# Norm parameters in one landing, spread by TensorE; one more weight slot; sums in two banks; the first units in halves

## The chip, the cores and the metric

The kernel runs on the 8 cores of one Trainium2 chip (two dies of four cores). Every core computes 64 of the 512 output rows from its own copy of the inputs, and no core waits for another. The metric is the device time in microseconds of the slowest core. Engines: PE is TensorE, DVE is VectorE, ACT is ScalarE, POOL is GpSimd, SP is SyncE, which here only issues transfers (DMAs).

## The reference

One decoder layer on x (512 x 1024, float32). One input projection feeds three mixers: 6 heads of forgetting attention ("fox"), 6 heads of block-sparse attention ("moba"), and a 256-channel recurrent block. Their outputs are RMS-normalised by heads of 64 and go through one output projection. Then two layer norms and a gated feed-forward:

```python
proj = jnp.einsum('bsd,dn->bsn', x, w_in[l])
fq, fk, fv, ff, mq, mk, mv, lx, lg = jnp.split(proj, IN_SPLITS, axis=-1)
y_fox  = fox_attention(heads(fq), heads(fk), heads(fv), log_sigmoid(ff + b_fgate))
y_moba = moba_attention(heads(mq), heads(mk), heads(mv))     # own block of 256 + past blocks
xc     = conv_b + sum(xp[:, j:j + S] * conv_w[j] for j in range(4))   # on lx, causal
r, i   = sigmoid(xg @ w_r + b_r), sigmoid(xg @ w_i + b_i)
h      = scan of  h = a*h + sqrt(1 - a*a)*(i*xc),   a = exp(8 * r * log_sigmoid(lam))
y      = headwise_rmsnorm(concat(y_fox, y_moba, gelu(lg) * h), out_norm_g)
x   = layer_norm(ALPHA * x + y @ w_out, ln1_g, ln1_b)
hid = silu(x @ w_ffn_gate) * (x @ w_ffn_up)
x   = layer_norm(ALPHA * x + hid @ w_ffn_down, ln2_g, ln2_b)
```

## The kernel before

**Units.** All weights and x arrive as units of up to 512 KB (128 partitions x 1024 floats). SP issues them in the order of the list `units`: X 0, VM 0, X 1, VM 1, X 2, LX 0, X 3, LX 1, then VM 2 and 3, K 0, QG 0 to 7, K 1 to 5, VF 0 to 3, O 0 to 7 (output projection), and then for each of six feed-forward tiles the gate-up units (GU) with the down units (DN) of the tile before. X is x transposed, VM and VF are the value weights of the two attentions (VM with the forget gate), LX the recurrent block, K the keys, QG queries and gelu gate. A planner gives each unit a landing place: `RAW` = 17 slots at first, and more (`raw_late`, `raw_more`, `raw_parts`, `raw_last`, `raw_early`) as earlier tensors are done with. `load` waits until the place is free, so the order of the units and the moment at which each place is released set when a transfer starts.

**Split products.** x, LX, K, VM and VF are used as a high part, rounded by ACT (`high` L535, `x_high` L543), and a low part, the remainder, from DVE (`low` L391, `x_low` L727; for VF POOL). Each product takes three matmuls: high x high, high x low, low x high. QG, O, GU and DN are used in plain float32 as they land.

**Order on each engine.** It is written out by hand. PE begins with 38 transposes of the identity into a spare bank (`warm_up`), then the products of VM 0 and 1 (`first_values`, L1038), 48 recurrence columns (`lru_columns`, L1013 to L1015), VM 2 (`values`, L1074 to L1076), the gates 0 and 1 (L1173), which need the convolution of both channel tiles, VM 3, gates 2 and 3, then keys, queries and attention, pair by pair. DVE, behind the low parts of the opening's units, makes the decay polynomial in `lam`, the first convolution (L762, L766), the low part of K 0, and the second convolution. The causal mask of the attention is the tile `kmask`; `masked` counts the six pairs for which it has been used.

**Mixing product.** `mix(n)` multiplies y tile n with O unit n; `rows_times` (L1089) puts the two halves of the 1024 output columns on partitions 0 to 63 and 64 to 127 of one PSUM bank (`B_ROWS`), 512 columns each. `residual` (L1167) adds ALPHA times x to it as a matmul with a scaled identity. The fox values: ACT and DVE copy `vf` out of PSUM (L575, L796), and `probs_times_values` (L1145) uses it.

**Layer norm.** DVE takes bn_stats of the 512 columns (L950), ACT and DVE exchange the halves' statistics between the two groups of 64 partitions, then mean and variance (L954), (sum - mean) * g (L962), and * rstd + b (L976). Parameters g and b lie in SBUF in `gb`, spread over 64 partitions each by the transfer itself: `load_norm` issues four transfers per layer norm. While DVE is at it, PE does 24 transposes of the identity. The second layer norm first makes z = ALPHA * x + sums on DVE (L948).

**Feed-forward.** For each tile PE does `gate_and_up` (L1270, 256 columns per matmul), `turn_gu` (transposes, L1279) and `down` (`rows_times`, 512 columns).

## Time and profile before

| | us |
|---|---|
| median of the two runs | 209.47 |
| the two runs | 198.94 and 220.0 |
| profiled execution, time | 199.77 |
| profiled execution, span of the slowest core (7) | 198.0 |
| spans of the cores | 195.4 to 198.0 |
| granted clock of TensorE, mean, by core | 0.988 to 0.995 |

The profile is of one execution, and its lines are of its slowest core unless a core is named. A span runs from the first to the last instruction; 1.8 us of the execution's time lie outside it. Of the two runs one is more than 10% above the other and above the profiled execution, with which the other agrees.

### The profile page before, as it was taken

Reading aid. Unit: us, or ns where it says so; the run is one execution under the profiler, and the core shown is the slowest. Engines: PE = TensorE matmul, PEld = TensorE weight load, DVE = VectorE, ACT = ScalarE, POOL = GpSimd, SP = SyncE. Lnnn points to the kernel's source line nnn. Section 1 sums busy time; section 2 is a strip of 40 time slices with the busy share of each in tenths; the row PEclk is TensorE's granted clock in tenths of the full one; section 3 lists DMA queues with packets and bytes.
Section 4 is the critical chain, followed back from the end, with each engine's and each line's share of the span. In section 5 each row is a group of like instructions: output and inputs, shape, how many; then the busy total and the mean of one; then the engine's idle time right before and its main releaser. Section 6 shows DMA issues by size and latency. Waiting matters only on the chain.

```text
span 198.0 us, 2804 instructions; the slowest of 8 cores (195.4 to 198.0 us)
## 1 busy us (share of the span) xinstructions
PE 188.0 (95%) x1105; PEld 133.9 (68%) x1105; DVE 78.6 (40%) x167; ACT 62.1 (31%) x114; POOL 15.6 (8%) x27
## 2 busy tenths in 40 slices
PE   6998999999999999999999999999999999999960
PEld 6997889875378888887999855656646455564410
DVE  0447997078849782552730122511010101001135
ACT  2456423369497355353421113420000000000121
POOL 7700000000000023312300000000000000000000
PEclk9999999999999999999999999999999999999997
DMA  5899999998799999903649899999999999999801
GB/s 148 255 299 304 353 328 331 360 323 263 240 305 304 321 299 315 333 25 98 223 132 281 264 353 330 351 341 339 343 350 306 295 335 314 261 355 330 351 0 53
DMA packets 16348, 55.00 MB, mean 278 GB/s; under 512 B 2000, under 2 KB 2256, under 8 KB 16336
## 3 DMA queue, kind: packets, MB, share of 16 engines
q1 hardware_dynamic: 16336, 54.84, 85.3%
q8 instruction: 8, 0.13, 0.3%
q14 instruction: 4, 0.03, 0.1%
HBM read 54.57 MB, written 0.26 MB: 277 GB/s over the span
## 4 chain that ended last, share of the span: by engine, by line
PE 85%; DMA 7%; DVE 4%; SPq 1%; ACT 1%; issue 1%; DVEq 0%
PE psum L1270 20%; PE psum L1089 17%; PE psum L1013 8%; PE psum L1014 8%; PE psum L1015 7%; DMA raw<-in_w_lx 7%; PE psum L1074 4%; PE psum L1075 4%; PE psum L1076 4%; PE psum L1145 3%; PE psum L1173 2%; PE psum L1279 2%; PE psum L1133 1%; SPq L450 1%; PE psum L1106 1%; DVE stats_all L950 1%
## 5 line engine op out<-in xcount | busy, mean ns | idle before, releaser
L1013 PE MATMUL psum<-x_hi,w_hi 128*128 128x512 f32 x64 | 26.7, 417 | 1.0 <-DVE w_lo L391 1.0
L1014 PE MATMUL psum<-x_lo,w_hi 128*128 128x512 f32 x64 | 25.4, 397 | 0.0
L1015 PE MATMUL psum<-x_hi,w_lo 128*128 128x512 f32 x64 | 25.2, 394 | 0.0
L1270 PE MATMUL psum<-raw,x_t 128*64 128x256 f32 x168 | 19.7, 382 | 0.0
L703 ACT ACTIVATE silu<-psum 128x256 f32<-128x256 f32 (+1 forms) x6 | 2.2, 366 | 53.7 <-PE psum L1279 53.7
L391 DVE TENSOR_TENSOR w_lo<-raw,w_hi 128x1024 fp32r<-128x1024 f32 (+1 forms) x12 | 13.8, 1159 | 9.1 <-ACT w_hi L535 8.9
L535 ACT ACTIVATE w_hi<-raw 128x1024 fp32r<-128x1024 f32 (+2 forms) x16 | 15.2, 950 | 6.1 <-DMA raw<-in_w_k 2.9
L1074 PE MATMUL psum<-w_hi,x_hi 128*128 128x384 f32 (+1 forms) x48 | 16.7, 349 | 0.0
L1270 PEld LDWEIGHTS psum<-raw,x_t 128*64 128x64 f32 x168 | 11.6, 137 | 6.9 <-issue 1.6
L1076 PE MATMUL psum<-w_hi,x_lo 128*128 128x384 f32 (+1 forms) x48 | 16.3, 339 | 0.0
L1075 PE MATMUL psum<-w_lo,x_hi 128*128 128x384 f32 (+1 forms) x48 | 16.3, 339 | 0.0
L1013 PEld LDWEIGHTS psum<-x_hi,w_hi 128*128 128x128 f32 x64 | 12.0, 188 | 4.7 <-issue 2.3
L391 POOL TENSOR_TENSOR w_lo<-raw,w_hi 128x768 fp32r<-128x768 f32 x4 | 8.4, 2111 | 81.6 <-ACT w_hi L535 81.6
L986 DVE COPY gu_rows<-psum 128x512 f32<-128x512 f32 (+1 forms) x6 | 3.9, 648 | 26.6 <-PE psum L1270 26.6
L1015 PEld LDWEIGHTS psum<-x_hi,w_lo 128*128 128x128 f32 x64 | 12.0, 188 | 2.9
L1014 PEld LDWEIGHTS psum<-x_lo,w_hi 128*128 128x128 f32 x64 | 12.1, 188 | 2.5 <-issue 0.2
L994 DVE TENSOR_TENSOR hid<-psum,silu 128x256 f32<-128x256 f32 (+1 forms) x6 | 2.4, 403 | 25.8 <-ACT silu L703 25.8
L1023 PE MATMUL psum<-ident 128*128 128x128 f32 x62 | 10.1, 341 | 1.9 <-POOL ident L496 1.9
L1023 PEld LDWEIGHTS psum<-ident 128*128 128x128 f32 x62 | 9.7, 182 | 2.8 <-POOL ident L496 1.9
L786 DVE CUSTOM_DVE_ANT_0 prob<-psum,kmask 128x512 f32<-128x512 f32 x6 | 4.2, 692 | 13.0 <-PE psum L1108 12.9
L1074 PEld LDWEIGHTS psum<-w_hi,x_hi 128*128 128x128 f32 x48 | 9.0, 188 | 0.4 <-issue 0.2
L1075 PEld LDWEIGHTS psum<-w_lo,x_hi 128*128 128x128 f32 x48 | 9.0, 188 | 0.4 <-issue 0.2
(176 smaller groups left out, 275.7 us busy)
## 6 DMA issues: line engine op xcount, KB each, us to landing
raw<-in_w_gu SPq DMA_DIRECT2D x21, 512.0 KB, 17.2
raw<-in_w_qg SPq DMA_DIRECT2D x8, 512.0 KB, 16.6
raw<-in_w_o SPq DMA_DIRECT2D x8, 512.0 KB, 8.4
raw_late<-in_w_gu SPq DMA_DIRECT2D x7, 512.0 KB, 9.6
raw_more<-in_w_dn SPq DMA_DIRECT2D x7, 512.0 KB, 17.5
raw<-in_w_k SPq DMA_DIRECT2D x6, 512.0 KB, 17.2
raw_parts<-in_w_dn SPq DMA_DIRECT2D x6, 512.0 KB, 16.5
raw_last<-in_w_gu SPq DMA_DIRECT2D x6, 512.0 KB, 16.1
```

Source lines behind the costliest of these rows:

```text
L391: engine.tensor_tensor(part(w_lo, w), raw_of(split[w]), f32(part(w_hi, w)), ALU.subtract)\
L535: nc.scalar.activation(part(w_hi, w), raw_of(split[w]), ACT.Copy).then_inc(w_hi_done, 1)
L1013: nc.tensor.matmul(dst, part(w_hi, w)[:, at], x_hi[:, c, :], start=c == 0, stop=False)
L1014: nc.tensor.matmul(dst, part(w_hi, w)[:, at], x_lo[:, c, :], start=False, stop=False)
L1015: last = nc.tensor.matmul(dst, part(w_lo, w)[:, at], x_hi[:, c, :], start=False, stop=c == DC - 1)
L1023: nc.tensor.transpose(psum[:, B_T, 0:P], ident[:, :], ident[:, :])
L1074: nc.tensor.matmul(dst, x_hi[:, c, rows], part(w_hi, w)[:, at], start=c == 0, stop=False)
L1075: nc.tensor.matmul(dst, x_hi[:, c, rows], part(w_lo, w)[:, at], start=False, stop=False)
L1076: last = nc.tensor.matmul(dst, x_lo[:, c, rows], part(w_hi, w)[:, at], start=False, stop=c == DC - 1)
L1089: last = nc.tensor.matmul(psum[rows_of(h), bank, :], rows, halves[:, h], start=first, stop=last_one)
L1145: last = nc.tensor.matmul(psum[:, B_PV[p], 0:P], v[:, j, cols], pt_of(p)[:, j, :], start=j == 0, stop=j == ST - 1)
L1270: last = nc.tensor.matmul(psum[rows_of(h), B_GU + t % 2, side * FB:(side + 1) * FB], x1_t[:, c, :], tile[:, at:at + FB], start=c == 0, sto ...
```

## The change

- **Opening.** X 0 and VM 0 come in two transfers each: first halves of both, then second halves; ACT and DVE round and subtract by halves, and PE's first twelve value products need the first halves only. LX 0 moves up in front of X 2. The warm-up has 30 transposes for 38.
- **One more landing place:** `RAW` is 18.
- **Sums in two banks.** `rows_times` makes four matmuls of 256 columns into two banks where it made two of 512 into one. The last two mixing units and the last two down units are used for the first columns first, and `first_cols` lets DVE begin.
- **Residual** on DVE for both layer norms, in 256-column steps with bn_stats behind each; `residual` and `alpha_ident` go, bn_aggr gets four groups instead of two.
- **Norm parameters.** Eight transfers of 2 x 512 floats, issued after DN 2 and after the last use of `kmask`, bring the four vectors into `kmask`, each twice. ACT makes a rounded copy, DVE two steps of 128 x 512 (high part in one pair of rows, remainder in the other), and PE spreads them with a matrix of ones (`sel`, 4 rows) over all partitions into PSUM (`spread_ln`, eight matmuls). The two `load_norm` groups go, with SP's wait for x1 ahead of the second. The 24 transposes in the first layer norm become three spreads, 4 transposes, a wait for the statistics, one spread, 10 transposes.

The core of the diff:

```diff
-    for t in range(LT):
-        units += [("X", 2 + t, x_t[2 + t], D), ("LX", t, w_lx[t], D)]
+    units += [("LX", 0, w_lx[0], D)] + [("X", i, x_t[i], D) for i in range(2, ST)]
+    units += [("LX", t, w_lx[t], D) for t in range(1, LT)]
...
-    RAW = 17
+    RAW = 18
...
-    B_GU, B_TR, B_ROWS = 3, 5, 0
-    B_X1 = (2, 1, 5, 6)
+    B_GU, B_TR = 3, 5
+    B_ROWS = (0, 1)
+    B_X1 = (5, 6, 5, 6)
+    B_LN = (4, 7, 2)
...
+    def ln_part(v, b):
+
+        if v < len(B_LN):
+            return psum[:, B_LN[v], half_cols(b)]
+        return psum[:, B_ROWS[b], FB:2 * FB]
...
-        def load_norm(n):
-            for i in range(2):
-                for b in range(2):
-                    sp.dma_start(gb[rows_of(b), i, :], ln_d[2 * n + i, b].partition_broadcast(ROWS)).then_inc(gb_in, 16)
-
-        for u in loads:
+        x_0, v_0 = units[0], units[1]
+        first = [(u, *halves_of(raw_of(u)), *halves_of(u[2])) for u in (x_0, v_0)]
+        for (u, dst, _, src, _), landed in zip(first, (x_half_in, v_half_in)):
+            sp.dma_start(dst, src).then_inc(landed, 16)
+        for u, _, dst, _, src in first:
+            sp.dma_start(dst, src).then_inc(raw_in[place[u[:2]]], 16)
+        for u in loads[2:]:
...
-            elif u[:2] == ("GU", 0):
-
-                load_norm(0)
-            elif u[:2] == ("DN", 15):
-                sp.wait_ge(x1_done, ST)
-                load_norm(1)
+            elif u[:2] == ("DN", 2):
+
+                sp.wait_ge(masked, PAIRS)
+                for v in range(NLN):
+                    for r in range(2):
+                        at = LN_AT * v + 2 * r
+                        sp.dma_start(kmask[at:at + 2, :], ln_d[v]).then_inc(ln_in, 16)
...
+        act.wait_ge(ln_in, 16 * 2 * NLN)
+        nc.scalar.activation(ln_hi[:, :], kmask[:, :], ACT.Copy).then_inc(ln_hi_done, 1)
...
+        dve.wait_ge(ln_hi_done, 1)
+        step(nc.vector.tensor_scalar(kmask[:, :], kmask[:, :], ln_whole[:, 0:1], None, ALU.mult))
+        settled()
+        nc.vector.scalar_tensor_tensor(ln_rows[:, :], f32(ln_hi[:, :]), ln_sign[:, 0:1], kmask[:, :], ALU.mult, ALU.add)\
+            .then_inc(ln_parts, 1)
...
         def stats(n):
 
-            dve.wait_ge(unit_used, number[(("O", YT - 1), ("DN", F // P - 1))[n]] + 1)
-            if n == 1:
-                step(nc.vector.scalar_tensor_tensor(z[:, :], x_res[:, :], ALPHA, psum[:, B_ROWS, :], ALU.mult, ALU.add))
+            for b in range(2):
+                if b == 0:
+                    dve.wait_ge(first_cols, n + 1)
+                else:
+                    dve.wait_ge(unit_used, number[(("O", YT - 1), ("DN", F // P - 1))[n]] + 1)
+                cols = half_cols(b)
+                step(nc.vector.scalar_tensor_tensor(z[:, cols], x_res[:, cols], ALPHA, psum[:, B_ROWS[b], 0:FB],
+                                                    ALU.mult, ALU.add))
                 settled()
-            nc.vector.bn_stats(stats_all[:, 0, :], sums_of(n)).then_inc(half_stats, 1)
+                ins = nc.vector.bn_stats(stats_all[:, b, :], z[:, cols])
+                if b == 0:
+                    step(ins)
+                else:
+                    ins.then_inc(half_stats, 1)
+            settled()
             dve.wait_ge(half_stats, n + 1)
-            nc.vector.tensor_copy(stats_all[ROWS:, 1, :], stats_all[0:ROWS, 0, :]).then_inc(halves_met, 1)
+            nc.vector.tensor_copy(stats_all[ROWS:, 2:4, :], stats_all[0:ROWS, 0:2, :]).then_inc(halves_met, 1)
             dve.wait_ge(halves_met, 2 * (n + 1))
             nc.vector.bn_aggr(mv[:, :], stats_all[:, :, :].rearrange("p b k -> p (b k)")).then_inc(var_done, 1)
...
-        def warm_up(n):
+        def warm_up(n, bank):
 
 
             for _ in range(n):
-                nc.tensor.transpose(psum[:, B_T, 0:P], ident[:, :], ident[:, :])
+                nc.tensor.transpose(psum[:, bank, 0:P], ident[:, :], ident[:, :])
+
+        def spread_ln(v):
+
+            for b in range(2):
+                last = nc.tensor.matmul(ln_part(v, b), sel[LN_AT * v:LN_AT * v + 4, :],
+                                        ln_rows[LN_AT * v:LN_AT * v + 4, half_cols(b)], start=True, stop=True)
+            last.then_inc(ln_spread, 1)
...
+            for j in range(2):
+                first_half = i == 0 and j == 0
+                if first_half:
+                    pe.wait_ge(x_half_hi, 1)
+                    pe.wait_ge(v_half_hi, 1)
+                else:
+                    pe.wait_ge(x_hi_done, i + 1)
+                    pe.wait_ge(w_hi_done, w + 1)
+                product(x_hi, w_hi, j, True, False)
+                if first_half:
+                    pe.wait_ge(x_half_lo, 1)
+                else:
+                    pe.wait_ge(x_lo_done, i + 1)
+                product(x_lo, w_hi, j, False, False)
+                if first_half:
+                    pe.wait_ge(v_half_lo, 1)
+                else:
+                    ready("VM", i)
+                last = product(x_hi, w_lo, j, False, True)
+            last.then_inc(unit_used, 1)
...
+        def rows_times(kind, n, rows, first, last_one, bs=range(2)):
+
+            halves = landed(kind, n).rearrange("p (h b c) -> p h b c", h=2, b=2)
+            for b in bs:
+                for h in range(2):
+                    last = nc.tensor.matmul(psum[rows_of(h), B_ROWS[b], 0:FB], rows, halves[:, h, b], start=first,
+                                            stop=last_one)
+            if 1 in bs:
+                last.then_inc(unit_used, 1)
+            elif last_one:
+                last.then_inc(first_cols, 1)
...
-        warm_up(38)
+        warm_up(30, B_T)
...
         mix(4)
-        residual()
         mean_square(6)
         mix(5)
-        mix(6)
-        mix(7)
+        for b in range(2):
+            mix(6, [b])
+            mix(7, [b])
...
-        warm_up(24)
+        pe.wait_ge(ln_parts, 1)
+        for v in range(NLN - 1):
+            spread_ln(v)
+        warm_up(4, B_X1[0])
+        pe.wait_ge(half_stats, 1)
+        spread_ln(NLN - 1)
+        warm_up(10, B_X1[0])
...
-        down(TILES - 1, dn_range(TILES - 1))
+        for b in range(2):
+            down(TILES - 1, dn_range(TILES - 1), [b])
```

On PE at the start of the program, before; `ident` is the identity, the rows of L1038 are the products of VM 0 and VM 1:

```order
1 L1023 MATMUL psum<-ident 128x128 x38
2 L1038 MATMUL psum<-w_hi,x_hi 128x390 x8
3 L1038 MATMUL psum<-w_hi,x_lo 128x390 x8
4 L1038 MATMUL psum<-w_lo,x_hi 128x390 x8
5 L1038 MATMUL psum<-w_hi,x_hi 128x390 x8
```

and now, on the same engine at the same place:

```order
1 L1102 MATMUL psum<-ident 128x128 x30
2 L1123 MATMUL psum<-w_hi,x_hi 128x390 x4
3 L1123 MATMUL psum<-w_hi,x_lo 128x390 x4
4 L1123 MATMUL psum<-w_lo,x_hi 128x390 x4
5 L1123 MATMUL psum<-w_hi,x_hi 128x390 x4
```

Eight transposes are gone, and the products go by half units of x and weight.

On PE from the end of the fox values to the first transposes of x1, before (L1089 is the mixing product, L1145 the fox product, L1156 the mean squares, L1256 the transposes of x1):

```order
385 L1089 MATMUL psum<-raw,y 64x512 x6
386 L1145 MATMUL psum<-pts,vf 128x128 x8
387 L1089 MATMUL psum<-raw,y 64x512 x2
388 L1145 MATMUL psum<-pts,vf 128x128 x4
389 L1156 MATMUL psum<-norms,headmean 128x64 x2
390 L1089 MATMUL psum<-raw,y 64x512 x2
391 L1167 MATMUL psum<-x_res,alpha_ident 128x512
392 L1156 MATMUL psum<-norms,headmean 128x64
393 L1089 MATMUL psum<-raw,y 64x512 x6
394 L1023 MATMUL psum<-ident 128x128 x24
395 L1256 MATMUL psum<-ident,x_res 128x128 x2
```

and now (L1107 spreads the parameters):

```order
391 L1196 MATMUL psum<-raw,y 64x256 x12
392 L1256 MATMUL psum<-pts,vf 128x128 x8
393 L1196 MATMUL psum<-raw,y 64x256 x4
394 L1256 MATMUL psum<-pts,vf 128x128 x4
395 L1267 MATMUL psum<-norms,headmean 128x64 x2
396 L1196 MATMUL psum<-raw,y 64x256 x4
397 L1267 MATMUL psum<-norms,headmean 128x64
398 L1196 MATMUL psum<-raw,y 64x256 x12
399 L1107 MATMUL psum<-ln_rows,sel 128x256 x6
400 L1102 MATMUL psum<-ident 128x128 x4
401 L1107 MATMUL psum<-ln_rows,sel 128x256 x2
402 L1102 MATMUL psum<-ident 128x128 x10
```

The product with `alpha_ident` is gone from between the mixing products, and the transposes behind them have become spreads and 14 transposes.

On SP's queue from the restart of the feed-forward's transfers, before:

```order
24 L450 DMA raw_early<-in_w_gu 128x1024
25 L455 DMA gb<-in_ln 64x512 x4
26 L450 DMA raw<-in_w_gu 128x1024
27 L450 DMA raw_more<-in_w_gu 128x1024
28 L450 DMA raw_more<-in_w_dn 128x1024
29 L450 DMA raw_parts<-in_w_dn 128x1024 x2
30 L450 DMA raw_more<-in_w_dn 128x1024
```

and now:

```order
25 L479 DMA raw_early<-in_w_gu 128x1024
26 L479 DMA raw<-in_w_gu 128x1024
27 L479 DMA raw_more<-in_w_dn 128x1024 x2
28 L479 DMA raw_parts<-in_w_dn 128x1024
29 L505 DMA kmask<-in_ln 2x512 x8
30 L479 DMA raw_parts<-in_w_dn 128x1024
```

With 18 slots every unit sits one place further on, so GU 15 is in before the value weights' places open; the parameters' eight transfers stand between DN 2 and DN 3.

## Rows read from the trace of the kernel before

**Rows 1.** Spans of the cores: us, mean granted TensorE clock.

```profile
core 0: 197.3 us, clock 0.995
...
core 7: 198.0 us, clock 0.994
```

**Rows 2.** The page's chain that ended last, shares of the span by engine.

```profile
PE 85%; DMA 7%; DVE 4%; SPq 1%; ACT 1%; issue 1%; DVEq 0%
```

**Rows 3.** Timeline of core 7, opening: start us, us, engine, line, what, [idle before <-releaser].

```profile
1.95 7.28 PE L1023 MATMUL psum<-ident 128*128 128x128 f32 x38 [1.95 <-POOL ident L496]
...
7.85 0.85 ACT L535 ACTIVATE w_hi<-raw 128x780 fp32r<-128x780 f32 x1 [0.98 <-DMA raw<-in_w_vm]
...
8.98 1.68 PE L1038 MATMUL psum<-w_hi,x_hi 128*128 128x390 f32 x8
...
18.76 0.47 PE L1013 MATMUL psum<-x_hi,w_hi 128*128 128x512 f32 x1 [0.95 <-DVE w_lo L391]
```

**Rows 4.** Timeline of core 7, second convolution and first gates.

```profile
30.86 0.55 DVE L762 TENSOR_SCALAR xc<-xb,par 128x512 f32<-128x512 f32 x1 [0.43 <-ACT xb L547]
31.45 2.33 DVE L766 SCALAR_TENSOR_TENSOR xc<-xb,par,xc 128x512 f32<-128x512 f32 x3
...
34.31 1.88 PE L1173 MATMUL psum<-xc,gate_w 128*128 128x512 f32 x4
```

**Rows 5.** Timeline of core 0, the same place.

```profile
21.59 0.86 ACT L535 ACTIVATE w_hi<-raw 128x780 fp32r<-128x780 f32 x1 [1.08 <-DMA raw<-in_w_vm]
...
30.38 0.54 DVE L762 TENSOR_SCALAR xc<-xb,par 128x512 f32<-128x512 f32 x1
...
33.33 1.13 PE L1173 MATMUL psum<-xc,gate_w 128*128 128x512 f32 x2 [0.29 <-DVE xc L766]
```

**Rows 6.** Timeline of core 7, from the residual product into the first layer norm.

```profile
121.38 1.12 PE L1167 MATMUL psum<-x_res,alpha_ident 128*128 128x512 f32 x2
...
122.61 2.80 PE L1089 MATMUL psum<-raw,y 128*64 128x512 f32 x12
...
125.33 2.84 PE L1023 MATMUL psum<-ident 128*128 128x128 f32 x24
125.52 0.70 DVE L950 BATCH_NORM_STATS2 stats_all<-psum 128x6 f32<-128x512 f32 x1 [1.81 <-PE psum L1089]
```

**Rows 7.** Windows of core 7: busy us by engine, PEclk, DMA share, GB/s.

```profile
5.00:10.00 5.00, 5.00 (x31) 5.00 (x31) 2.48 (x2) 2.38 (x3) 3.58 (x7) 1.00 0.89 258
...
165.00:170.00 5.00, 5.00 (x34) 2.27 (x32) 0.69 (x1) 0.00 (x0) 0.00 (x0) 1.00 0.97 320
170.00:175.00 5.00, 5.00 (x46) 3.08 (x44) 0.42 (x1) 0.39 (x1) 0.00 (x0) 1.00 0.96 237
```

**Rows 8.** DMA issues of core 7 in 99.9 to 100.6 us: KB, us to landing.

```profile
raw_parts<-in_w_dn SPq DMA_DIRECT2D x1, 512.0 KB, 10.2
```

**Rows 9.** Chain of core 7 in the feed-forward: start us, us, what.

```profile
159.23 1.73 PE psum L1270 x16
...
166.87 3.43 PE psum L1089 x16
```

**Rows 10.** Timeline of core 7, DVE in the tail.

```profile
191.29 0.69 DVE L948 SCALAR_TENSOR_TENSOR z<-x_res,psum 128x512 f32<-128x512 f32 x1 [2.99 <-PE psum L1089]
...
193.29 0.47 DVE L962 SCALAR_TENSOR_TENSOR z<-z,mv,gb 128x256 f32<-128x256 f32 x1
```

**Rows 11.** Chain of core 3 at its end.

```profile
171.52 17.66 DMA raw_more<-in_w_dn
189.18 0.04 issue
189.22 1.10 PE psum L1089 x4
```

**Rows 12.** Timeline of core 7, copies of the fox values and first fox product.

```profile
113.28 1.02 DVE L796 COPY vf<-psum 128x384 f32<-128x384 f32 x2 [10.65 <-PE psum L1076]
...
115.90 2.05 PE L1145 MATMUL psum<-pts,vf 128*128 128x128 f32 x16
```

**Rows 13.** Timeline of core 7, SP, first group of norm parameters.

```profile
91.29 2.50 SPq L455 DMA_DIRECT2D gb<-in_ln  x4
```

**Rows 14.** The tile `gb` of core 7 in 90 to 94 us.

```profile
DMA to landing us min/median/max: 5.3/5.5/6.3
```

More of the change, by code:

```diff
@@ L31 @@
 TILES = -(-F // WIDE)
+NLN = 4
+LN_AT = P // NLN
 VCOLS = DMOBA
@@ L128, in hymba_rows @@
     mixing.close()
+    spreading = ExitStack()
+    ln_rows = sb(spreading, "ln_rows", [P, BN], F32R)
+    spreading.close()
     x1_t = sb(common, "x1_t", [P, DC, ROWS])
@@ L821, in recur, with half_low @@
             step(nc.vector.tensor_tensor_scan(xb[:, t, 0:S], a_t[:, t, :], th[:, t, :], 0.0, ALU.mult, ALU.add))
[L823 to L828 removed]
+        def half_low(lo, u, hi, j):
+            return nc.vector.tensor_tensor(halves_of(lo)[j], halves_of(raw_of(u))[j], f32(halves_of(hi)[j]), ALU.subtract)
+        x_0, v_0 = units[0], units[1]
+        dve.wait_ge(x_half_hi, 1)
+        half_low(x_unit(x_lo, 0), x_0, x_unit(x_hi, 0), 0).then_inc(x_half_lo, 1)
+        dve.wait_ge(v_half_hi, 1)
+        half_low(part(w_lo, 0), v_0, part(w_hi, 0), 0).then_inc(v_half_lo, 1)
+        dve.wait_ge(x_hi_done, 1)
+        half_low(x_unit(x_lo, 0), x_0, x_unit(x_hi, 0), 1).then_inc(x_lo_done, 1)
+        dve.wait_ge(w_hi_done, 1)
+        half_low(part(w_lo, 0), v_0, part(w_hi, 0), 1).then_inc(w_lo_dve, 1)
+        x_low(1)
+        low("VM", 1)
+        low("LX", 0)
+        x_low(2)
+        x_low(3)
+        low("LX", 1)
         for i in range(ST):
@@ L1082, in landed, with own_times @@
             return raw_of(u)
-        def rows_times(kind, n, rows, bank, first, last_one):
-            tile = landed(kind, n)
-            halves = tile.rearrange("p (j h c) -> p h j c", h=2, c=P if kind == "QG" else BN)
+        def own_times(n, rows, bank, first, last_one):
+            tile = landed("QG", n)
+            halves = tile.rearrange("p (j h c) -> p h j c", h=2, c=P)
             for h in range(2):
@@ L1157, in mean_square, with mix @@
                 .then_inc(ms_mm, 1)
-        def mix(n):
+        def mix(n, bs=range(2)):
             if n == 0:
```

118 lines of the change are left out of this document (69 added, 49 removed).

## The prediction

> **What bounds the kernel now.** Read first the spans of the cores, then the page's chain, then the stretches where the chain leaves TensorE. The eight cores do the same work on their own rows, so the time is the slowest core's: core 7 with 198.0 us, core 0 close behind with 197.3 [rows 1]. TensorE holds 85% of the chain [rows 2]. So an edit counts only where TensorE waits (opening, first layer norm, tail) or where its own rows get fewer or more.
>
> Opening, core 7: the identity transposes keep TensorE busy from 1.95 us for 7.28 us, and the first value product starts at 8.98 us [rows 3]. Its data were there earlier: ScalarE rounded the weight unit at 7.85 us, for 0.85 us [rows 3]. After the 48 value products comes a gap: the first recurrence column starts at 18.76 us, 0.95 us of it waiting for VectorE's low part of that weight [rows 3].
>
> What to see next is who is nearly late behind TensorE. The gates need the convolution of both channel tiles on VectorE. On core 7 VectorE stood idle for only 0.43 us before the second convolution (30.86 us), which ends at 31.45 + 2.33 = 33.78 us, and the gates start at 34.31 us [rows 4]. On core 0 there was no idle time: VectorE began that convolution at 30.38 us straight after other work, TensorE waited 0.29 us for it, and the gates started at 33.33 us [rows 5]. That VectorE queue hangs on transfers: the rounding of the last value unit waited until 21.59 us for its landing [rows 5].
>
> **The change, part by part** (bold signs are what I add to a core's span).
>
> Opening. Eight of 38 warm-up transposes go. The 24 before the first layer norm took 2.84 us, 0.12 us each [rows 6]; the 38 averaged 0.19 us [rows 3], so the first of them ran slower, and the eight dropped at the end are of the fast kind: 8 x 0.12, some 0.9 us. With units of half size the first product could start before the rounding at 7.85 us now begins, so the shorter warm-up still sets the start: 8.98 - 0.9 = 8.1 us. The products run on without a gap (they take 9 us, and the units behind keep their places), and LX 0, now the fifth transfer instead of the sixth, should have its low part by about 16 us, so core 7's wait of 0.95 us goes too. TensorE is then 0.9 us early on an ordinary core and about 2.0 us early on core 7.
>
> But the next wait is in sight. Its VectorE queue (low parts of LX 1, VM 2, VM 3, the decay polynomial, first convolution, low part of K 0) hangs on landings that the change doesn't bring forward. On core 7 the second convolution can move up by its 0.43 us of idle time: end at 33.35, gates 0.05 us later at 33.4, a gain of 34.31 - 33.4 = 0.9 us of the 2.0. On core 0 it can't move: gain 0. From the gates on TensorE's rows are dense to the mixing product and the gain is kept.
>
> The halves also cost. X 0 and VM 0 (0.92 MB) come in rows of 2 KB and 1.6 KB instead of 4 and 3.1. In the stretch in which the old norm parameters came in 2 KB rows the queue moved 237 GB/s, against 320 just before [rows 7]; the opening moved 258 anyway [rows 7]. 0.92 MB at 237 instead of 258 is 0.3 us, at 237 instead of 320 1.0 us; a gain is excluded, since the bytes are the same. I take **+0.3**, nearest to the opening's own row, with ends 0 and +1.0. It delays everything that hangs on landings, so it adds to both cores' gates.
> Transfers overlap: one unit in mid-kernel took 10.2 us from issue to landing [rows 8], and 0.5 MB at 258 to 320 GB/s is 1.6 to 2 us, so some five are under way at once. The Trainium skill ("DMA: Bandwidth & Descriptors", the part on measured bandwidth) has a rule against splitting: batch transfers to 1 MiB or more, those under 64 KB being dominated by their descriptors; and its anatomy of one DMA gives, for GpSimd's path, a fixed part of about 2 us each. Paid in series that would be, as an estimate from this page, +4 us for the two added transfers; the overlap in the trace speaks against it.
>
> The residual. The product with alpha_ident is two records from 121.38 us, and the mixing products follow at 122.61 us with the small mean-square product (about 0.25 us) between [rows 6]. Removing it gives **-0.96** (bounds -0.8 and -1.1), if the last norm is ready: mean-square 6 then ends about 121.8, its Ln, Exp and norm took about 1.0 us, and mix(7) now starts at 123.1. It is ready by 0.2 us.
>
> Matmuls of 256 columns. Per 512 KB unit the down products took 3.43 us for 4 units, 0.858 us each, and gate-up, which already uses 256 columns, 1.73 us for 2, 0.865 us each [rows 9]. 22 down and 8 mixing units x 0.0075 = **+0.23** (ends 0 and twice that).
>
> First layer norm. Before, one bn_stats of 512 columns, 0.70 us from 125.52 us [rows 6]. Now four DVE steps of 256 columns, two of them under TensorE's second half (0.86 us). A 256-column step took 0.47 us against 0.69 for 512 [rows 10], so one is about 0.48 with its gap. The first two take 0.96 us from 0.09 us after the first half, ending 0.15 us after TensorE; the second two end at about +1.1 us, against +0.8 before: **+0.28** (ends +0.15 and +0.45). Reading the parameters from PSUM should cost nothing: the step that reads sums from PSUM takes 0.69 us for 512 columns, no more per column than the 0.47 us for 256 with all operands in SBUF [rows 10]. The spreading products and 14 transposes stand where 24 transposes stood and end before x1 is there. The last ten end some 0.6 us before x1 is there; TensorE idled 0.95 us before 18.76 us, and the product behind that gap took 0.47 us, no sign of a slower clock [rows 3].
>
> Tail. Before, 0.69 us from 191.29 us and then 0.70 us of full-width steps after TensorE ended [rows 6, 10]; now the same +1.1 us as above: **-0.37** (ends -0.2 and -0.5).
>
> Transfers later on. The eight parameter loads of 128 KB go, and one more slot lets one more unit land before the slots run out. That costs nothing and moves the end of the weight stream forward by some 3 us. On core 3 the last down unit landed only at 171.52 + 17.66 = 189.18 us and TensorE waited for it [rows 11], so this core gains about 0.6 us more; the cores that set the time had the data already.
>
> The new landing. SP waits for the last masking after DN 2, then issues eight 4 KB transfers; DN 3 and all later units queue behind that, covered by the 10.2 us that a unit lies in the queue [rows 8]. ScalarE waits for the landing ahead of its copies of vf; VectorE has two 512-column steps ahead of its own; behind the copies waits the first fox product. VectorE's copies started at 113.28 us and took 1.02, the product started at 115.90 us [rows 12]; 0.9 us earlier that is 112.4 and 115.0. SP needed 2.50 us for four parameter loads [rows 13], so eight take 5.0 us; DN 2 is issued where DN 1 was, about 100.5 - 0.9 us, at up to 1.3 us for the issue, so they run from 100.9 to 105.9, and the old ones, in a nearly empty queue, landed after 5.3 to 6.3 us [rows 14]: landing about 111.2. With 0.6 us of ScalarE and 1.3 of VectorE the copies start at 113.1, end at 114.1 and still meet 115.0. Cost **0**; the cover of 0.9 us is gone when the landing is later than 112.1.
>
> Sum. Common part: -0.96 + 0.23 + 0.28 - 0.37 = -0.82. Core 7: 198.0 - 0.9 + 0.3 - 0.8 = 196.6. Core 0: 197.3 + 0.3 - 0.8 = 196.8. The slowest is 196.8, down 1.2 from 198.0; the profiled execution took 199.77, so 198.6 us. The listed median, 209.47, lies midway between runs of 198.94 and 220.0; the profiled execution agrees with the lower, so I measure from the middle of these two, 199.4, which gives 198.2. I forecast **198.3 us**, a gain of half a per cent. A measurement of this kernel can tell about 2% from no change, that is 195.4 or 203.4.
>
> **Rivals.**
> The opening's gain arrives in full (15%). For it: landings differ from core to core, and on core 7 VectorE had time to spare [rows 4]. Then core 0 too gains 0.9 us and there is no transfer cost: 199.4 - 0.9 - 0.8 - 0.5 = 197.2 us. Against: core 0's rows.
> The small transfers slow the stream (10%). Mechanism: every transfer added holds up those behind it, here by 1.0 us at the start, and by the row-size price in full: 198.3 + 0.7 + 0.7 = 199.7 us. This is the skill's rule in its milder form ("DMA: Bandwidth & Descriptors").
> Slower: the norm parameters land late (10%). If they lie in the queue as long as a unit does, the last, issued about 105.9 us, lands 10.2 us later, at 116.1 [rows 8]. Then the fox product starts at 116.1 + 0.6 + 1.3 + 1.0 = 119.0 instead of 115.0: +4.0, or 202.3 us. It decides from a landing of 112.1 us on. For it: late in the stream a unit took 17.66 us [rows 11]. Against: the queue has only just restarted there.
> The halves do nothing (5%): the first product starts as before, because data or clock come later than 8.1 us; 199.4 - 0.8 + 0.3 = 198.9 us, inside the forecast's own range.
> The forecast itself holds 60%, with 197.3 to 199.3.
>
> **Range.** 196.4 to 200.6 holds the forecast and the first, second and fourth rivals with the bounds of their terms; the late landing is left out. Faster by over 2% needs 3 us more than the sum gives: 5%. Slower by over 2% needs the late landing at its worst: 5%. Within: 90%.
>
> **What would show it.** First value product near 8.1 us; no gap before the first column; gates on core 0 still near 33.3 to 33.6 and led by VectorE; no alpha product; vf copies right when TensorE ends the value products; first transposes of x1 about 3.2 us after the last mixing product; 1.1 us from the last down product to the copies of the statistics; no core waiting for the last down unit. Wrong would make me: ScalarE idle for ln at 112 us or later, VM 3 landing a microsecond earlier or later than now, or half-rate products after the shorter warm-up.

## The result, and the profile after

The changed kernel took 198.41 us (median of 27 runs), the kernel before 199.55 us (26 runs on the same chip). Ratio **0.9941**, 95% interval 0.9926 to 0.9956: a gain of 0.6%, 1.2 us, below what counts as faster. All ratios and mean spans leave out the executions that stand well above the others of their kernel, most of them near 220 us with less clock granted to some cores; one of the two runs behind the 209.47 us listed before was such. The profiled execution of the changed kernel took 197.73 us; its cores lie closer together than before, 194.4 to 195.6 us against 195.4 to 198.0 [rows 1].

Spans of the cores after:

```profile
core 0: 195.5 us, clock 0.994
...
core 6: 195.6 us, clock 0.993
core 7: 194.9 us, clock 0.992
```

**Opening.** Timeline of core 7 after, the counterpart of [rows 3] and [rows 4]:

```profile
1.95 6.09 PE L1102 MATMUL psum<-ident 128*128 128x128 f32 x30 [1.95 <-POOL ident L527]
7.79 0.96 PE L1123 MATMUL psum<-w_hi,x_hi 128*128 128x390 f32 x4
...
12.33 1.06 ACT L575 ACTIVATE w_hi<-raw 128x1024 fp32r<-128x1024 f32 x1 [0.98 <-DMA raw<-in_w_lx]
...
16.46 0.39 PE L1092 MATMUL psum<-x_hi,w_hi 128*128 128x512 f32 x1
...
20.48 0.85 ACT L575 ACTIVATE w_hi<-raw 128x780 fp32r<-128x780 f32 x1 [0.79 <-DMA raw<-in_w_vm]
...
29.83 2.33 DVE L817 SCALAR_TENSOR_TENSOR xc<-xb,par,xc 128x512 f32<-128x512 f32 x3
32.21 1.98 PE L1280 MATMUL psum<-xc,gate_w 128*128 128x512 f32 x4
```

and of core 0, the counterpart of [rows 5]:

```profile
6.81 0.95 PE L1123 MATMUL psum<-w_hi,x_hi 128*128 128x390 f32 x4
...
21.08 0.86 ACT L575 ACTIVATE w_hi<-raw 128x780 fp32r<-128x780 f32 x1 [0.93 <-DMA raw<-in_w_vm]
...
30.44 2.33 DVE L817 SCALAR_TENSOR_TENSOR xc<-xb,par,xc 128x512 f32<-128x512 f32 x3
...
32.82 1.98 PE L1280 MATMUL psum<-xc,gate_w 128*128 128x512 f32 x4 [0.99 <-DVE xc L817]
```

Core 7's first product came at 7.79 us (8.98 before), its first column at 16.46 (18.76) without a gap, its gates at 32.21 (34.31). Core 0's TensorE now waits 0.99 us for the convolution (0.29 before). On all eight cores the gates start 0.05 us behind the second convolution's end. Read core 0's chain from the rounding of the last value unit: 21.08 to 32.82 us is 11.74 us; before it was 21.59 to 33.33 [rows 5], the same 11.74. On that core VectorE's queue has not changed its length, only the moment at which that unit landed.

**From the mixing products to the end.** Timeline of core 6 after, the counterpart of [rows 6] and [rows 10]:

```profile
121.29 1.90 PE L1196 MATMUL psum<-raw,y 128*64 128x256 f32 x16
122.48 0.42 DVE L1017 SCALAR_TENSOR_TENSOR z<-x_res,psum 128x256 f32<-128x256 f32 x1 [1.00 <-PE psum L1196]
...
123.12 0.51 PE L1107 MATMUL psum<-ln_rows,sel 4*128 4x256 f32 x6
...
126.34 0.59 PE L1363 MATMUL psum<-ident,x_res 128*128 128x128 f32 x2 [0.41 <-DVE x_res L1053]
...
188.55 0.42 DVE L1017 SCALAR_TENSOR_TENSOR z<-x_res,psum 128x256 f32<-128x256 f32 x1 [2.15 <-PE psum L1196]
...
189.87 0.43 DVE L1020 BATCH_NORM_STATS2 stats_all<-z 128x6 f32<-128x256 f32 x1
190.32 0.21 ACT L737 ACTIVATE stats_all<-stats_all 64x12 f32<-64x12 f32 x1 [2.95 <-DVE stats_all L1020]
```

The transposes of x1 follow the end of mixing by 126.34 - 123.12 = 3.22 us; before it was 128.34 - 125.33 = 3.01 [rows 6]. Chain of core 6 in the feed-forward, against [rows 9]:

```profile
157.28 1.73 PE psum L1377 x16
...
164.92 3.45 PE psum L1196 x32
```

Twice the matmuls for four down units, 3.45 us for 3.43. Over all cores, gates to the first transposes of x1 took 94.0 us before and 93.4 after, from there to the end 69.6 to 69.9 before (core 3, which waited for data, left out) and 69.3 after. No core waits for the last down unit (the latest landed at 184.1 us, core 3's before at 189.18 [rows 11]; on average it lands 4.1 us earlier, where the prediction had some 3).

**The new landing**, core 6, against [rows 12]:

```profile
100.38 2.84 SPq L505 DMA_DIRECT2D kmask<-in_ln  x8
...
109.65 0.63 ACT L724 ACTIVATE k_hi<-kmask 128x512 fp32r<-128x512 f32 x1 [5.50 <-DMA kmask<-in_ln]
...
110.32 0.49 DVE L995 TENSOR_SCALAR kmask<-kmask,ln_whole 128x512 f32<-128x512 f32 x1 [8.99 <-ACT k_hi L724]
...
110.84 0.75 DVE L997 SCALAR_TENSOR_TENSOR ln_rows<-k_hi,ln_sign,kmask 128x512 fp32r<-128x512 f32 x1
...
111.89 1.02 DVE L847 COPY vf<-psum 128x384 f32<-128x384 f32 x2 [0.30 <-PE psum L1175]
...
114.52 2.05 PE L1256 MATMUL psum<-pts,vf 128*128 128x128 f32 x16
```

The parameters were there at 109.65 us, and the copies of `vf` started when TensorE released them.

### The profile page after: what moved, and what is told of

Same layout as the page of the kernel before. It is cut to its first block, busy times and chain, and to the rows that moved or that the text cites. A ratio compares the mean times of both kernels' runs of the same rounds, so it can differ in the third digit from the quotient of the medians.

```text
span 194.9 us, 3068 instructions; the slowest of 8 cores (194.4 to 195.6 us)
## 1 busy us (share of the span) xinstructions
PE 186.0 (95%) x1213; PEld 140.2 (72%) x1213; DVE 81.1 (42%) x176; ACT 63.4 (33%) x117; POOL 21.0 (11%) x45
## 4 chain that ended last, share of the span: by engine, by line
PE 78%; DVE 9%; DMA 6%; SPq 3%; issue 2%; ACT 1%; DVEq 0%
PE psum L1377 20%; PE psum L1196 13%; DMA raw<-in_w_vm 6%; PE psum L1092 6%; PE psum L1094 6%; PE psum L1093 6%; PE psum L1188 4%; PE psum L1175 4%; PE psum L1173 4%; PE psum L1174 4%; PE psum L1256 3%; SPq L479 2%; DVE xc L817 2%; PE psum L1280 2%; PE psum L1386 2%
## 5 line engine op out<-in xcount | busy, mean ns | idle before, releaser
L1377 PE MATMUL psum<-raw,x_t 128*64 128x256 f32 x176 | 20.6, 381 | 0.0
L1377 PEld LDWEIGHTS psum<-raw,x_t 128*64 128x64 f32 x176 | 12.3, 137 | 6.4 <-issue 0.3
L420 DVE TENSOR_TENSOR w_lo<-raw,w_hi 128x1024 fp32r<-128x1024 f32 (+1 forms) x11 | 12.8, 1161 | 9.7 <-ACT w_hi L575 9.6
L575 ACT ACTIVATE w_hi<-raw 128x1024 fp32r<-128x1024 f32 (+2 forms) x15 | 14.4, 958 | 7.1 <-DMA raw<-in_w_k 4.0
L1173 PE MATMUL psum<-w_hi,x_hi 128*128 128x384 f32 (+1 forms) x48 | 16.7, 347 | 0.0
L1102 PE MATMUL psum<-ident 128*128 128x128 f32 x44 | 8.1, 358 | 1.9 <-POOL ident L527 1.9
L1175 PEld LDWEIGHTS psum<-w_hi,x_lo 128*128 128x128 f32 x48 | 9.0, 188 | 0.0
## 6 DMA issues: line engine op xcount, KB each, us to landing
raw<-in_w_qg SPq DMA_DIRECT2D x8, 512.0 KB, 16.4
raw_late<-in_w_gu SPq DMA_DIRECT2D x6, 512.0 KB, 11.1
```

The lines of the kernel that those rows point to most:

```text
L420: engine.tensor_tensor(part(w_lo, w), raw_of(split[w]), f32(part(w_hi, w)), ALU.subtract)\
L575: nc.scalar.activation(part(w_hi, w), raw_of(split[w]), ACT.Copy).then_inc(w_hi_done, 1)
L1102: nc.tensor.transpose(psum[:, bank, 0:P], ident[:, :], ident[:, :])
L1173: nc.tensor.matmul(dst, x_hi[:, c, rows], part(w_hi, w)[:, at], start=c == 0, stop=False)
L1175: last = nc.tensor.matmul(dst, x_lo[:, c, rows], part(w_hi, w)[:, at], start=False, stop=c == DC - 1)
L1377: last = nc.tensor.matmul(psum[rows_of(h), B_GU + t % 2, side * FB:(side + 1) * FB], x1_t[:, c, :], tile[:, at:at + FB], start=c == 0, sto ...
```

## The experiments

Three sets, each on another chip, each timed beside the kernel before on that chip. The chip of set A granted less clock. "Mean span" is the mean over all eight cores and the executions compared, less that of the kernel before in the same set; it is steadier than the time, which is the slowest core's.

| run | set | ratio to before, 95% | mean span, us |
|---|---|---|---|
| e1_opening_only | A (clock 0.94) | 0.9946, 0.992 to 0.9972 | -0.49 |
| e2_all_but_opening | A | 0.9894, 0.9855 to 0.9933 | -2.07 |
| e3_warm38 | A | 0.9876, 0.984 to 0.9913 | -2.19 |
| e4_conv_first | A | 0.9844, 0.9814 to 0.9873 | -3.18 |
| e9_after_again | B (0.993) | 0.9934, 0.9916 to 0.9952 | -1.25 |
| e4b_conv_first | B | 0.9893, 0.987 to 0.9917 | -2.03 |
| e5_extra_product | B | 1.0002, 0.9983 to 1.002 | -0.41 |
| e10_cols_before | B | 1.0007, 0.9988 to 1.0026 | +0.16 |
| e6_ln_late | C (0.993) | 1.0223, 1.0176 to 1.0271 | +2.48 |
| e8_no_first_cols | C | 1.0005, 0.997 to 1.0039 | +0.43 |
| e11_conv_warm24 | C | 0.9868, 0.9824 to 0.9912 | -2.10 |
| e1b_opening_only | C | 1.0026, 0.9985 to 1.0068 | +0.15 |

e9 is the changed kernel itself. On sets A and C it was not run, so a comparison with it there is one over two chips.

### The two halves of the change: e1, e2, and e1 again

e1 is the kernel before with the new opening; e2 is the changed kernel with the old one. The core of e1's edit (e2's is its reverse):

```diff
+        for (u, dst, _, src, _), landed in zip(first, (x_half_in, v_half_in)):
+            sp.dma_start(dst, src).then_inc(landed, 16)
...
-        warm_up(38)
+        warm_up(30)
```

> The kernel before with the change's opening alone (halves, LX 0 moved up, 30 transposes). My theory, that VectorE's work behind the landings of the last value units sets the gates, gives a small gain: the gates move from 31.8 to 34.3 us across cores to some 32 to 33, TensorE waits for VectorE there, and the time falls by 0.2 to 0.6 us (ratio 0.997 to 0.999). The rival, that an earlier first product is worth its full earliness, gives 1.5 us or more (ratio 0.992).

> The changed kernel with the old opening (whole units, LX 0 behind X 2, 38 transposes). The residual, the two banks, the steps by halves, the parameters and the slot are in. My theory gives most of the gain here: 0.8 to 1.1 us faster than before (ratio 0.995), gates where they were before. The rival that the gain comes from the opening gives no gain here (ratio 0.999 to 1.0).

> The kernel before with only the opening of the change (halves, LX 0 ahead of X 2, 30 warm-up transposes), the same as in e1, on whichever chip this is. Theory of the prediction (gates bound by VectorE, core 7 gains 0.6 us net, core 0 loses 0.3): 0.4 us below the kernel before, ratio 0.998. What the changed kernel's trace says (slowest gates at 33.0 instead of 34.3 us): 1.0 us or more off the slowest core of such an execution, but the other executions of the kernel before need not have a core at 34.3; ratio 0.996 to 0.997. The rest of the change (residual, narrower steps, layer norms) is then the other 0.3% of the 0.6%.

On set A the opening gave 0.5%, on set C nothing that can be told (-0.15% to +0.7%). The mean span agrees: -0.49 us, of which 0.3 is clock by the reckoning below, and +0.15 us. What the opening does is better read from the gates. Their mean start over the cores was 32.9 us in the trace of before and 32.8 in e10's, whose opening is the old one; 32.5 in the traces of the changed kernel, of e9 and of e5. On set A it was 33.5 in e2, with the old opening, and 32.8 in e1. The traces of set C have only the new one, and there the gates stand at 32.8 (e6), 33.0 (e8) and 33.1 us (e1b), with the last value unit rounded at 20.9 to 21.4 us on average. So the opening gives 0.3 to 0.4 us on an average core of the first chip and of set B, about as much as the landings differ between chips, and a gain on set C is not shown. The rest of the change gives the remainder of the 1.25 us of e9.

e2's 2.07 us on set A is more than any sum of its parts, and most of the excess is the clock there. Windows of core 2, e1 (us, busy of PE, PEld, DVE, ACT, POOL, PEclk, DMA share, GB/s):

```profile
145.00:160.00 15.00, 15.00 (x94) 7.56 (x92) 1.81 (x3) 0.38 (x1) 0.00 (x0) 0.82 1.00 315
165.00:180.00 15.00, 15.00 (x99) 7.81 (x97) 1.54 (x3) 0.61 (x2) 0.00 (x0) 0.82 1.02 327
190.00:195.00 5.00, 5.00 (x29) 2.26 (x30) 0.85 (x2) 0.52 (x2) 0.00 (x0) 0.81 0.00 0
```

and of the same core, e2:

```profile
170.00:180.00 10.00, 10.00 (x78) 6.07 (x76) 0.42 (x1) 0.38 (x1) 0.00 (x0) 0.81 1.02 342
185.00:195.00 10.00, 10.00 (x90) 6.26 (x88) 1.14 (x3) 1.95 (x3) 0.00 (x0) 1.00 0.00 0
```

There the granted clock falls to 0.81 in spells, three in the feed-forward of e1's core 2 and two in e2's. Why one fewer is open. Span times (1 - clock), averaged, is 11.9 us for the kernel before and 10.4 for e2: 1.5 of the 2.07 us.

### The warm-up and VectorE's order: e3, e4, e4 again, e11

e3 is the changed kernel with the long warm-up.

```diff
-        warm_up(30, B_T)
+        warm_up(38, B_T)
```

> The changed kernel with 38 warm-up transposes again. My theory: the first value product starts 0.9 us later (7.4 to 8.7 us), the gates start within 0.2 us of the changed kernel's, and the time is the same (ratio to before 0.994). The rival, TensorE's own start counts: 0.9 us slower than the changed kernel (ratio 0.998).

First products came at 7.4 to 9.0 us, gates at 32.0 to 34.4. On four cores (0, 4, 6 and 7) the gates come 0.3 to 0.6 us behind the convolution's end, so TensorE is the later one again, and on the other four VectorE still is: eight transposes more use up what the early start gave. That is 0.5 us later on average than in e1, where 0.2 was expected. The time can't be told from e2's.

e4 is the changed kernel with both convolutions ahead of the low part of K 0.

```diff
+        conv(0)
+        conv(1)
+        low("K", 0)
...
-        conv(0)
-        low("K", 0)
-        conv(1)
```

The new lines stand ahead of the decay polynomial, the old ones behind it.

> The changed kernel with VectorE's decay polynomial and the low part of K 0 moved behind the second convolution, into 6 us in which VectorE was idle. My theory: VectorE is at the second convolution in time, the gates start when TensorE is there, about 31.7 us, 1.1 us earlier on most cores; some of it may be taken back where ScalarE waits for K 1 and K 2, so 0.6 to 1.1 us faster than the changed kernel (ratio to before 0.989 to 0.991). The rival, the gates wait for something else (the gate weights, the recurrence copies): no gain, ratio 0.994.

> The changed kernel with both convolutions ahead of the low part of K 0 on VectorE, the same as in e4, this time beside the changed kernel. Theory: in the changed kernel the gates wait for VectorE on every core, so moving the convolutions up by the low part's 1.35 us brings the gates forward by 0.7 to 1.0 us until TensorE's own 15.45 us from first column to gates is the bound; the whole kernel gains the same 0.7 to 1.0 us, some 0.4% more than the changed kernel. Rival (the low part of K 0, now later, is waited for by the keys that follow the gates): the gain at the gates is given back at the first key product and the time is that of the changed kernel within 0.1 us.

Timeline of core 1, e4b:

```profile
29.33 2.32 DVE L817 SCALAR_TENSOR_TENSOR xc<-xb,par,xc 128x512 f32<-128x512 f32 x3
31.57 1.22 DVE L420 TENSOR_TENSOR w_lo<-raw,w_hi 128x1024 fp32r<-128x1024 f32 x1
...
32.19 1.02 PE L1280 MATMUL psum<-xc,gate_w 128*128 128x512 f32 x2
```

The convolution ends 0.54 us before the gates, which now follow TensorE's own products. Mean span -0.78 us against e9, within what was expected, and nearly nothing was given back: from the gates to x1 it took 93.3 us, in the changed kernel 93.4 (core 3 alone took 0.4 us more than the others). The expectation named the low part of K 0 alone; the edit moves the polynomial behind the convolutions too, so this run doesn't say which of the two gave it. This version stands below both kernels: 0.9893 of the one before, where the changed kernel has 0.9934, and the two intervals just touch. It is still less than the 2% that count as faster. e4 on set A points the same way: mean span -3.18 us, where e3, with the old order and eight transposes more, had -2.19.

e11 adds a shorter warm-up to e4.

```diff
-        warm_up(30, B_T)
+        warm_up(24, B_T)
```

> The kernel of e4 (both convolutions ahead of the low part of K 0) with 24 warm-up transposes for 30. In e4's traces the cores whose first transposes run at the slower pace for longest start the first product at 7.9 us and the first column at 16.7 us, the others at 6.6 to 7.0 and 16.2 us, these waiting for the rounding of VM 1. Theory: the slow cores lose up to 6 transposes of 0.12 to 0.23 us and are then bound by that rounding too; the slowest gates come 0.3 to 0.5 us earlier, and the time is 0.2 to 0.4 us below e4b. Rival (the slower pace of TensorE's start ends with time, not with the number of transposes): the first products run at that pace instead, as many us are given back, and the time is that of e4b. Third: the parameters' landing takes the bound once the gates are early, which eats the gain on the cores where it lands last.

Timeline of core 1, e11:

```profile
1.95 5.38 PE L1102 MATMUL psum<-ident 128*128 128x128 f32 x24 [1.95 <-POOL ident L527]
6.98 1.28 PE L1123 MATMUL psum<-w_hi,x_hi 128*128 128x390 f32 x4
8.09 0.88 PE L1123 MATMUL psum<-w_hi,x_lo 128*128 128x390 f32 x4
...
10.32 0.95 PE L1123 MATMUL psum<-w_hi,x_hi 128*128 128x390 f32 x4 [0.62 <-ACT w_hi L640]
...
17.31 0.39 PE L1092 MATMUL psum<-x_hi,w_hi 128*128 128x512 f32 x1
```

The product starts at 6.98 us, its first four matmuls take 1.28 us where the next four take 0.88 (the slower pace has moved into them), and the rounding of the next half is waited for. The first column came at 16.7 us on average, in e4b at 16.4. Mean span -2.10 us, e4b on its chip -2.03: nothing that can be told. The second theory (the slow pace is a matter of time) and the wait for data hold, the first does not. The third does not show: the first fox product began 3.9 us or more behind ScalarE's copy of the parameters on every core, where it can follow after 2.98 us (e6 below).

### The residual: e5

```diff
+        pe.wait_ge(x_own_in, 16)
+        nc.tensor.matmul(psum[:, B_X1[0], :], headmean[:, :], x_res[:, :], start=True, stop=True)
```

> The changed kernel with one product of 128 x 512 added where the scaled identity stood (a product of a constant matrix with the residual rows into a free bank, its result unused). It prices the term of -0.96 us by putting its like back. Theory: TensorE's rows are dense there and nothing waits for a later norm, so all of it is on the path: the mixing products start 0.95 us later and the time is 0.9 to 1.0 us (0.5%) above the changed kernel, about that of the kernel before. Rival (TensorE would wait there for the last norm anyway): under 0.3 us above the changed kernel, and the changed kernel's gain comes from elsewhere.

Timeline of core 6, e5:

```profile
120.18 1.13 PE L1356 MATMUL psum<-x_res,headmean 128*128 128x512 f32 x2
121.14 0.33 PE L1267 MATMUL psum<-norms,headmean 128*128 128x64 f32 x2
```

On every core the last mixing product starts 9.14 to 9.15 us behind the first fox product, in the changed kernel 8.28: **0.87 us**, all of it on the path. Mean span +0.84 us against e9. The theory holds.

### Narrow products: e10

```diff
+            if kind != "QG" and not first and not last_one:
+                for b in range(2):
+                    for h in range(2):
+                        last = nc.tensor.matmul(psum[rows_of(h), bank, b * FB:(b + 1) * FB], rows,
...
```

> The kernel before with 6 of its 8 mixing units and 20 of its 22 down units in four products of 256 columns instead of two of 512, in the same bank, all else unchanged. Theory of the sum (0.0075 us a unit, what lies between the unit costs of down and gate-up): +0.2 us, ratio 1.001 against the kernel before, on any chip. Rival, for the larger gain of the kernels with narrow products on the chip with spells of lower clock: there the narrow products shorten the time at granted clock 0.81 by 1.5 us or more, and this kernel stands 0.7% below the kernel before; its mean granted clock would then be 0.950 against 0.942.

First transposes of x1 to the last down unit: 62.41 to 62.42 us on all cores of e10, before 62.31 to 62.32 on the seven cores that did not wait: 0.10 us for 20 units, 0.005 each. Mean span +0.16. This chip showed no spells of lower clock, so whether narrow products shorten them stays open.

### First columns first: e8

```diff
-        for b in range(2):
-            mix(6, [b])
-            mix(7, [b])
+        mix(6)
+        mix(7)
```

and the same for the last two down units; VectorE's wait for `first_cols` becomes one for the last unit.

> The changed kernel without the order of first columns first: the last two mixing units and the last two down units are used whole, and VectorE begins with the sums when both banks are done. It prices what lets the layer norm's steps on 256 columns begin under TensorE's second half. Theory (the prediction's two terms, which count two of four steps as hidden): the four steps then take 1.95 us behind TensorE instead of 1.1, so each layer norm costs 0.8 to 0.9 us more, the time is 1.6 to 1.8 us above the changed kernel and 0.3% above the kernel before. Rival (the statistics' exchange, not the steps, sets the end): under 0.5 us.

Timeline of core 7, e8:

```profile
124.12 0.42 DVE L1015 SCALAR_TENSOR_TENSOR z<-x_res,psum 128x256 f32<-128x256 f32 x1 [1.87 <-PE psum L1194]
...
125.82 0.21 ACT L737 ACTIVATE stats_all<-stats_all 64x12 f32<-64x12 f32 x1 [3.95 <-DVE stats_all L1018]
```

All four steps stand behind TensorE, whose mixing products end at 123.97 us: the first layer norm takes 0.86 us longer than in the changed kernel, the tail 0.78, 1.64 together, as expected. Without this order the rest of the change is worth nothing that can be told (1.0005).

### Parameters late: e6

```diff
-            elif u[:2] == ("DN", 2):
+            elif u[:2] == ("GU", 17):
```

> The changed kernel with the eight parameter transfers issued three units later (after GU 17 instead of DN 2). It tests the slower rival of the prediction and the point from which it decides. In the traces of the changed kernel ScalarE began its copy of the landed parameters at 109.3 to 110.7 us, the copies of vf started 1.85 us behind that where they waited for it, and the first fox product 1.76 us behind these; the product starts 81.6 us behind the gates when nothing waits, so with gates at 33.0 the landing decides from 111.0 us on (not from 112.1, as the prediction had it). Theory (the transfers wait for the bytes queued ahead of them): three units of 0.5 MB at some 330 GB/s put the landing 4.7 us later, at 114 to 115 us on the slow cores, and the time is 3 to 4 us (1.5 to 2%) above the changed kernel. Rival (a small transfer's landing hangs on its own issue alone): 1.5 us later, 111 to 112 us, and 0.3 to 1.0 us above the changed kernel. Second rival (the landing never mattered): no difference.

The mean start of ScalarE's copy moved from 108.7 us (changed kernel; 109.1 in e9) to 114.1, by 5.4 or 4.9: the bytes ahead decide, as the theory had it with 4.7. Timeline of core 2, e6:

```profile
117.13 0.63 ACT L724 ACTIVATE k_hi<-kmask 128x512 fp32r<-128x512 f32 x1 [10.50 <-DMA kmask<-in_ln]
...
118.99 1.02 DVE L847 COPY vf<-psum 128x384 f32<-128x384 f32 x2
120.11 3.76 PE L1256 MATMUL psum<-pts,vf 128*128 128x128 f32 x16 [3.04 <-issue]
```

The product follows ScalarE's start by 2.98 us, not by the 3.61 of my expectation, so the landing decides from 78.6 us behind the gates: 111.6 us with gates at 33.0, 112.0 with the 33.4 of the prediction, whose 112.1 was right. The 111.0 that I put on record for e6 was not. The time stands 2.8% above the changed kernel, an estimate over two chips (1.0223 against 0.9941), with three executions of e6. That is more than the 1.5 to 2% expected, and the mean span rose by 3.7 us where TensorE's wait was 2.5 on average (0 to 4.1 by cores). The rest is the clock. Windows of core 2, e6:

```profile
34.00:36.00 2.00, 2.00 (x3) 0.70 (x3) 0.00 (x0) 0.35 (x1) 0.00 (x0) 0.50 0.99 338
...
116.00:118.00 2.00, 1.07 (x10) 0.43 (x6) 0.20 (x1) 0.87 (x2) 0.00 (x0) 1.00 1.18 334
118.00:120.00 2.00, 0.00 (x0) 0.00 (x0) 1.97 (x4) 0.52 (x2) 0.00 (x0) 0.82 0.81 289
120.00:122.00 2.00, 1.90 (x9) 1.93 (x10) 0.01 (x1) 0.00 (x0) 0.00 (x0) 0.50 1.04 375
...
124.00:126.00 2.00, 2.00 (x9) 0.86 (x8) 0.41 (x2) 0.26 (x1) 0.00 (x0) 0.50 1.06 334
126.00:128.00 2.00, 2.00 (x18) 1.78 (x19) 0.49 (x3) 0.72 (x4) 0.00 (x0) 0.97 0.98 326
```

and of core 5, where the wait was 1.3 us:

```profile
114.00:116.00 2.00, 0.88 (x8) 0.91 (x9) 1.02 (x3) 0.00 (x0) 0.00 (x0) 1.00 0.94 317
116.00:118.00 2.00, 2.00 (x19) 1.44 (x17) 0.89 (x4) 0.49 (x2) 0.00 (x0) 1.00 0.96 342
```

On core 2 the granted clock fell to 0.50, the lower of the two levels, and stayed there for 6 us of work. From the first fox product to the last mixing product it took 11.1 us there, against 8.3 us on cores 3, 5 and 6, which waited 1.8 us or less. Core 2 had such a stretch once more, and not from the parameters: TensorE waited 1.90 us for the second convolution, the gates started at 33.73 us, and the clock was at 0.50 from 34.0 to 37.4 us. From the gates to the first fox product this core took 86.4 us; 81.6 is what a core of the changed kernel needs and 3.0 the wait for the parameters, so 1.8 us are that stretch (an estimate).

## Why the prediction was right, and where not

**The bound** (TensorE, slowest core): right.

**Opening: this step failed.** As the prediction put it, core 7 gains 0.9 us at the gates and core 0 gains nothing, both less 0.3 us for the halves: gates at 33.6 to 33.7 on both. Measured: 32.21 on core 7, 32.82 on core 0, 32.96 on the latest. What was right: the first product (8.1 predicted, 7.79 measured on core 7), no gap before the first column, VectorE as the next wait on every core, and about the price of the halves: the last value unit landed on average at 20.7 us instead of 20.3, 0.4 later (0.3 predicted), though no run parts the halves from the new order of the units.

Two things were wrong. First, I took core 0's landing at 21.6 us as a fixed property of that core. It was the latest of eight landings from 19.6 to 21.6 us in one execution; in the changed kernel they ran from 19.9 to 21.2. On cores 3, 5 and 6 the unit landed 1.1 to 1.3 us later than before, which the prediction had named as a sign of being wrong. Second, on core 7 I took VectorE's 0.43 us of idle time as all the room that its queue had. In the kernel before that queue was late from its head on, on core 7:

```profile
16.30 1.06 ACT L535 ACTIVATE w_hi<-raw 128x1024 fp32r<-128x1024 f32 x1 [1.63 <-DMA raw<-in_w_lx]
...
17.39 1.22 DVE L391 TENSOR_TENSOR w_lo<-raw,w_hi 128x1024 fp32r<-128x1024 f32 x1 [1.46 <-ACT w_hi L535]
...
20.10 1.74 ACT L535 ACTIVATE w_hi<-raw 128x780 fp32r<-128x780 f32 x2
```

VectorE waited 1.46 us for the rounding of LX 0 and had no gap above 0.11 us from then up to the 0.43 us. So the way from the rounding of the last value unit (20.99 us, the second of the two in the last line) to the gates (34.31) was 13.32 us there, and not the 11.74 of core 0. With LX 0 moved up, the whole queue moved up until that last unit bound it: 20.48 to 32.21 us is 11.73. Of core 7's 2.1 us some 1.6 are this and 0.5 the earlier landing. In the changed kernel the chain has this length on all eight cores, to 0.01 us. The slowest gates came 1.35 us earlier in these two traces, the average ones 0.4.

**Why the time was still met.** The kernel before's profiled execution had an unusually slow core 7: its slowest span is 198.0 us, where the mean of the slowest spans over 23 executions of set B is 197.4, and 196.1 for the changed kernel. The prediction's gain of 1.2 us fits that 1.3; it came from too small a gain measured off too late a core 7. That the two errors cancel is luck.

**From the gates to the end** the sum said -0.82 us, the traces say -1.0:

| term | predicted | measured | by |
|---|---|---|---|
| residual | -0.96 (-0.8 to -1.1) | -0.87 | e5 |
| 256 columns | +0.23 (0 to +0.46) | +0.12 in the trace, +0.16 mean span | e10 |
| first layer norm | +0.28 (+0.15 to +0.45) | +0.21 | 3.01 to 3.22 us |
| tail | -0.37 (-0.2 to -0.5) | about -0.5 | from the last down product's end to ScalarE's copy 1.50 us on core 7 before, 0.96 on core 6 after; 0.05 given back behind it |

All lie in their bounds. A step of 256 columns took 0.42 and 0.43 us where 0.47 was read from [rows 10], which is why both layer norms came out better: 0.96 us from the end of the last down product (189.36) to ScalarE's copy at 190.32, for the 1.1 predicted.

**The new landing**: estimated for 111.2 us; ScalarE's copy began between 105.5 and 110.3, at 108.7 on average. The eight issues took 2.84 us on core 6, not 5.0, about the difference. Cost 0, cover to 112: right, as e6 shows from the other side.

**Rivals.** The opening in full was true of core 7 (2.1 us, both waits gone) and not of the average core; the sum of this rival also took off 0.5 us for which it names no source. The small transfers did not slow the stream by the 1.0 us of the second rival: the landings came 0.4 us later in this pair of traces, and 0.15 us on set A (e1 against e2). The slower rival was real: 1.2 to 2.2 us of landing time away on the slower cores, 0.6 us on core 0 of e9, which is the same kernel, and 0.5 us on core 7 of e8. Its price of 4 us was if anything low (e6 stands some 5.7 us above the changed kernel in time, over two chips). No run tried the extra landing place by itself.

## What to carry to other kernels

A landing time read on one core of one execution is a draw, not a constant: take the spread over all cores, and carry the chain behind it (here 11.74 us) as the fixed part. When TensorE's start is moved up, look at once for what stands in VectorE's queue ahead of the next consumer; here reordering that queue gave 0.8 us, more than the new opening itself. Before a wait is put ahead of TensorE's work, compute the time at which it begins to decide and keep more than the scatter of landings away from it.

## What the runs showed of the hardware

In e6, waits of TensorE of 1.3 and 1.8 us ahead of the fox product left its granted clock at 1.00; waits of 2.3 to 4.1 us there (cores 0, 1, 2, 4 and 7) were followed by 0.50, half rate, 1.2 GHz, which cost 1.6 to 2.8 us beyond the wait. The length of the wait alone doesn't part the two: a wait of 1.90 us before the gates (core 2 of e6) was followed by 0.50, one of 2.12 us at the same place (core 4 of e8) was not. So a TensorE that is early at the gates can lose more than it waits; what decides stays open here.

The first transposes ran at the slower pace (0.21 us each, later 0.11) for 12 to 28 of their number in one and the same program, depending on core and execution, and a shorter warm-up moved that pace into the products (e11). The Trainium skill ("TensorE: Matmul & The Clock Gate", Part 1) says that the warm-up is a budget of time and not of matmuls, and varies from run to run; these traces agree.

The chip of set A granted 0.81 of the clock in spells of 4.5 to 17 us during dense matmuls, the two cores of a pair (0 and 1, 2 and 3, and so on) in step, the pairs out of step. The Trainium skill (the same page, "Seeing it yourself") has a peak-current limiter at 13/16 that takes a whole die. 0.81, which is neither of the clock's two levels, is that ratio, but here pairs of one die fell at different times and rose again under load. The traces of the first chip and of set B show none at the same work. On set C, the profiled execution of e1b (221.88 us) has cores 0 and 1 at 0.81 from 51 to 210 us without a break, and cores 2 and 3 of the same die at 1.00 throughout; the other traces of that chip show none.
